# A two-layer hybrid trunk on eight cores: queues, banks, weight slots and the order of work at the seams between stages

## The chip, the cores and the metric

The kernel runs on the 8 cores of one Trainium2 chip, each with its own share of the batch and the same program. The metric is device time in microseconds (us) of the slowest core. A core has five engines with a queue each: TensorE (PE, matmuls), VectorE (DVE), ScalarE (ACT), GpSimd (POOL) and SyncE (SP). SP, ACT and POOL can issue DMAs, which 16 DMA engines of the core carry out. TensorE's clock is granted at one of two levels, 1.2 or 2.4 GHz; the profile gives the granted share of the upper one.

## The reference, cut to what matters

```python
for l in range(2):                                   # DEPTH
    sh1, sc1, g1, sh2, sc2, g2 = silu(cond) @ w_mod + b_mod
    h = rmsnorm(x) * (1 + sc1) + sh1                 # D_MODEL 1024
    zx, zg, zf, zc, zs, zgate = split(h @ w_in)
    y_a = (gelu(zg) * rglru_both_directions(dwconv4(zx))) @ lru_out
    y_b = fft2_real(zf) @ fourier_out
    y_c = silu(layernorm(dwconv31(za * sigmoid(zb)))) @ conf_out
    y_d = (bs * dwconv3(cs * xs)) @ sc_out
    x = x + g1 * (sum_i(sigmoid(zgate_i + b_gate_i) * y_i) @ w_o)
    h2 = rmsnorm(x) * (1 + sc2) + sh2
    a, v = split(dwconv3x3(h2 @ ffn_up))             # 2 x 2816 channels
    x = x + g2 * ((gelu(a) * v) @ ffn_down)
y = rmsnorm(x) * final_g
```

A core holds 1536 tokens: 512 context tokens (two sequences of 256, one-row convolutions) and 1024 latent tokens (a 16 x 64 grid).

## The kernel before, in words

Channels lie on the partitions, tokens along the free dimension, in three blocks of 512 tokens (`BLK`, b = 0 to 2). `XS` holds x in float32 as 8 channel tiles, `hT` the modulated norm in bf16. A tile of a projection is one PSUM bank of 128 x 512, filled by 8 matmuls (22 in the down projection). The 8 banks are handed out in a ring: `banks(lo, hi)` names the ring's banks, `bank()` takes the next, and PE waits until its last content was read.

Each engine has a program written out in order; an engine runs its list strictly in that order and waits on counting semaphores. What PE does sets the order:

- start: the 24 units of `w_mod` of layer 0 are spread, the first 8 (`mod` 0 to 7) come first, with `sums` of the squares of x block 0 between `mod` 5 and 6. `square` (ACT), `sums` (PE, a matmul with ones), `root` (ACT, Ln and Exp), `scaled` (DVE, x times the root, into a ring of three buffers) and `affine` (ACT, into `hT`) make a norm; `affine` needs `derive`, which needs `mod` 4 to 7.
- `zg`: 12 tiles (3 blocks x 4), with the norm of the next block between, and their gelus on ACT.
- eight steps `c` of the recurrence (`conv`, `recur`, the scans on DVE), in which ACT, DVE and PE wait for one another in turn; then `GSEQ`, the other branches and the 32 gate steps; in layer 0 the 40 remaining `mod` units follow its gate steps.
- `wo`, 24 tiles; each adds to x (DVE), and the sums of the next norm follow three tiles behind.
- the ConvFFN: `up(j, b)` makes two tiles (a and v) for 128 channels; ACT (`pada`) and DVE (`padv`) copy them into the padded buffer `PD`; SP copies `PD` twelve times per j (4 groups of 32 partitions, 3 shifts) into `RF[j % 2]`, and PE convolves from there with diagonal weights `DG`. PE runs `up(j + 2)` ahead of convolution j. Copies of j wait for convolution j - 2, `pada`/`padv` of j + 2 for the copies of j. `RF[0]` and most of `RF[1]` lie in `XS`, whose content is stored to HBM (`xD`) first; the last piece of `RF[1]` lies in weight slots 6 and 7.
- `dn`: 24 tiles of 22 matmuls, with the sums of the next norm in the middle of the tile after; x comes back from `xD` tile by tile.

Weights come as units of 128 x 2048 (float32 in HBM, bf16 in `WS`, cast by the DMA), all issued by POOL. `WS` has 8 slots. `place_units` gives each unit, in the order of use, the slot that comes free first by PE's steps; `section` issues units in that order, and the first whose slot is still in use holds back all behind it. Before the change `wo` 0 and 1 may use slots 6 and 7 alone, `wo` 2 and 3 and `up` slots 0 to 5.

SP issues everything else: the three blocks of x at the start (block 0 at once, 1 and 2 after `mod` 4 and 6), the shifted copies, the stores and loads of x, and the output.

## Time and profile before

| | |
|---|---|
| median of 3 runs (lowest, highest) | 2783.72 us (2468.36, 2787.34) |
| profiled execution: time; span of its slowest core | 2473.54 us; 2472.0 us |
| spans of the 8 cores | 2456.0 to 2472.0 us |
| PE busy | 2186.3 us, 88% of the span |
| DVE, ACT, POOL busy | 971.3, 950.3, 419.5 us (39%, 38%, 17%) |
| mean granted clock of TensorE | 0.941 |
| DMA | 340.61 MB, mean 138 GB/s |

The profile is of one execution, on the slowest core. Busy shares are averages over the stages; what a seam costs is read from the waits there.

### The profile page before, as it was taken

Reading aid. Unit: us, or ns where it says so; the run is one execution under the profiler, and the core shown is the slowest. Engines: PE = TensorE matmul, PEld = TensorE weight load, DVE = VectorE, ACT = ScalarE, POOL = GpSimd, SP = SyncE. Lnnn points to the kernel's source line nnn. Section 1 sums busy time; section 2 is a strip of 40 time slices with the busy share of each in tenths; the row PEclk is TensorE's granted clock in tenths of the full one; section 3 lists DMA queues with packets and bytes.
Section 4 is the critical chain, followed back from the end, with each engine's and each line's share of the span. In section 5 each row is a group of like instructions: output and inputs, shape, how many; then the busy total and the mean of one; then the engine's idle time right before and its main releaser. Section 6 shows DMA issues by size and latency. Waiting matters only on the chain.

```text
span 2472.0 us, 36091 instructions; the slowest of 8 cores (2456.0 to 2472.0 us)
## 1 busy us (share of the span) xinstructions
PE 2186.3 (88%) x12944; PEld 963.2 (39%) x12944; DVE 971.3 (39%) x1341; ACT 950.3 (38%) x1360; POOL 419.5 (17%) x421
## 2 busy tenths in 40 slices
PE   2487978999998989997998788799999999999797
PEld 1133323444443434443443333244444444444343
DVE  1136574135445422322122656722644442322213
ACT  2556773254222522222145666523622252222211
POOL 1123334111112011110002323500000201111000
PEclk9698978999999999998998899799999999999898
DMA  9253444765876599999443434344352459999922
GB/s 189 65 108 78 75 97 71 157 114 117 193 133 123 146 231 236 228 221 256 127 109 84 86 82 89 74 95 90 76 153 35 120 136 232 228 228 225 259 46 103
DMA packets 117253, 340.61 MB, mean 138 GB/s; under 512 B 21076, under 2 KB 21332, under 8 KB 117080
## 3 DMA queue, kind: packets, MB, share of 16 engines
q1 hardware_dynamic: 84392, 220.78, 34.7%
q0 software_dynamic: 32688, 117.52, 27.7%
q8 instruction: 109, 1.79, 0.3%
q14 instruction: 64, 0.52, 0.1%
HBM read 267.47 MB, written 25.20 MB: 118 GB/s over the span
## 4 chain that ended last, share of the span: by engine, by line
PE 72%; SPq 7%; DMA 6%; ACT 6%; issue 4%; DVE 4%; POOL 0%; DVEq 0%; ACTq 0%; POOLq 0%
PE ps L457 53%; PE ps L739 9%; SPq L1455 6%; PE ps L722 5%; PE ps L506 2%; DMA XS<-PD 2%; DMA XS<-xin 2%; ACT XS L757 1%; DMA WS<-wpack 1%; DVE R L1074 1%; DVE R L981 1%; ACT R L757 1%; PE ps L489 1%; SPq L1416 1%; ACT L757 1%
## 5 line engine op out<-in xcount | busy, mean ns | idle before, releaser
L457 PE MATMUL ps<-hT,WS 128*128 128x512 bf16 x5568 | 1282.6, 386 | 56.8 <-ACT hT L757 30.6
L457 PEld LDWEIGHTS ps<-hT,WS 128*128 128x128 bf16 x5568 | 547.0, 99 | 751.2 <-issue 134.9
L1297 POOL DMA_DIRECT2D WS<-wpack x226 | 124.6, 559 | 1454.3 <-PE ps L457 412.0
L755 ACT ACTIVATE PD<-ps 128x512 bf16<-128x512 f32 x204 | 113.9, 599 | 479.1 <-DMA XS<-PD 194.5
L457 PE MATMUL ps<-R,WS 128*128 128x512 bf16 x1152 | 284.2, 384 | 12.5 <-DMA WS<-wpack 10.8
L995 DVE CAST PD<-ps 128x512 bf16<-128x512 f32 x180 | 117.9, 689 | 429.1 <-DMA XS<-PD 166.9
L757 ACT ACTIVATE TG<-ps,dpl 128x512 f32<-128x512 f32 x192 | 132.0, 687 | 375.9 <-PE ps L457 375.8
L739 PE MATMUL ps<-R,WS 128*128 128x512 bf16 x1056 | 237.5, 381 | 0.0
L722 PE MATMUL ps<-XS,DG 96*32 96x512 bf16 x2156 | 156.6, 408 | 44.3 <-DMA XS<-PD 31.0
L991 DVE SCALAR_TENSOR_TENSOR TG<-TG,ps 128x512 f32<-128x512 f32 x144 | 99.0, 687 | 236.9 <-ACT TG L757 207.5
L457 PEld LDWEIGHTS ps<-R,WS 128*128 128x128 bf16 x1152 | 111.7, 99 | 148.9 <-issue 22.3
L739 PEld LDWEIGHTS ps<-R,WS 128*128 128x128 bf16 x1056 | 103.6, 98 | 126.9 <-issue 3.8
L757 ACT ACTIVATE TG<-ps,ppt 128x512 f32<-128x512 f32 x156 | 105.8, 689 | 109.9 <-PE ps L722 94.2
L755 ACT ACTIVATE PD<-XS 128x512 bf16<-128x512 f32 x72 | 43.0, 625 | 240.4 <-DVE XS L991 193.2
L991 DVE SCALAR_TENSOR_TENSOR R<-ps,ppt,TG 128x512 bf16<-128x512 f32 x132 | 97.5, 750 | 87.5 <-ACT TG L757 53.4
L457 PE MATMUL ps<-PD,WS 128*128 128x512 bf16 x192 | 74.6, 472 | 60.0 <-ACT R L757 19.7
L981 DVE TENSOR_TENSOR R<-R,TG 128x512 bf16<-128x512 bf16 (+1 forms) x160 | 126.1, 791 | 0.0
L722 PEld LDWEIGHTS ps<-XS,DG 96*32 96x32 bf16 x2156 | 67.0, 101 | 129.9 <-issue 80.5
L991 DVE SCALAR_TENSOR_TENSOR XS<-ps,modT,XS 128x512 f32<-128x512 f32 x48 | 36.0, 751 | 186.5 <-PE ps L739 186.5
L1304 POOL TENSOR_TENSOR DG<-ident4t,PT 96x768 bf16<-96x768 bf16 (+3 forms) x76 | 91.8, 1211 | 99.1 <-PE ps L722 98.8
L1316 POOL TENSOR_TENSOR XS<-XS 128x1536 f32<-128x1536 f32 x16 | 53.4, 3336 | 300.6 <-ACT XS L757 300.6
L757 ACT ACTIVATE R<-ps,dpl 128x512 f32<-128x512 f32 x144 | 87.4, 692 | 14.7 <-PE ps L457 14.6
(114 smaller groups left out, 1696.6 us busy)
## 6 DMA issues: line engine op xcount, KB each, us to landing
WS<-wpack POOLq DMA_DIRECT2D x218, 512.0 KB, 9.6
XS<-PD SPq DMA_DIRECT2D x462, 212.8 KB, 8.1
XS<-PD SPq DMA_DIRECT2D x256, 96.4 KB, 2.2
XS<-xD SPq DMA_DIRECT2D x24, 768.0 KB, 9.8
WS<-PD SPq DMA_DIRECT2D x66, 212.8 KB, 8.7
xD<-XS SPq DMA_DIRECT2D x6, 2048.0 KB, 8.8
XS<-XS SPq DMA_DIRECT2D x96, 101.5 KB, 2.2
XS<-PD SPq DMA_DIRECT2D x96, 96.2 KB, 5.9
```

The costliest lines, as they stand in the source:

```text
L457: ins = h.matmul(out, lhsT=a, rhs=b, start=(i == 0), stop=(i == n - 1))
L722: ins = h.matmul(gview(ps[32 * g:32 * g + 32, :], b), lhsT=dg[0:96, o:o + 32], rhs=src, start=(kr == krs[0]), stop=(kr == krs[-1]))
L739: ins = h.matmul(ps[:, :], lhsT=us[k // 8][:, 256 * (k % 8) + 128 * (m % 2):256 * (k % 8) + 128 * (m % 2) + 128], rhs=ffact[:, k, BLK[b]], ...
L755: ins = h.activation(out=out, in_=in_, func=func, scale=scale)
L757: ins = h.activation(out=out, in_=in_, func=func, bias=bias, scale=scale)
L981: h.tensor_tensor(out=out, in0=in0, in1=in1, op=op).then_inc(dve_done, tick("dve", key, gives))
L991: h.scalar_tensor_tensor(out=out, in0=in0, scalar=scalar, in1=in1, op0=op0, op1=op1).then_inc(dve_done, tick("dve", key, gives))
L995: h.tensor_copy(out=out, in_=in_).then_inc(dve_done, tick("dve", key, gives))
L1297: h.dma_start(out=WS[:, slot, 0:n], in_=wpack[state["next"]][:, 0:n]).then_inc(ws_full[slot], 16)
L1304: h.tensor_tensor(out=dgr.of((name, l, i))[0:K, 0:32 * nq].rearrange("p (a b) -> p a b", b=32), in0=ident4[0:K, 1 if name == "conf" else 0 ...
L1316: h.tensor_tensor(out=sdir[d], in0=adir[d], in1=adir[d], op=ALU.mult).then_inc(pool_done, tick("pool", ("s2", l, c, d)))
L1455: h.dma_start(out=RF[j % 2][g][32 * s:32 * s + 32, :].rearrange("p (t n) -> p t n", t=2)[:, :, 0:1702], in_=PD[32 * g:32 * g + 32, 2 * (j ...
```

## The change

All of it lies at the borders between stages; the matmuls, their number and sizes stay as they are, and so do all bytes moved.

- The blocks of x are issued by POOL, in the row of the weight units: block 0 behind `mod` 3, block 1 behind `zg` 0, block 2 behind `zg` 1.
- The squares of layer 0's first norm: channel tiles 0 to 3 on ACT, 4 to 7 on DVE. The gelus of `zg` block b come after the norm of block b + 1; its sums come two tiles earlier on PE.
- Layer 1's `zg` uses seven banks instead of five, and its last norm block is mixed with the gelus.
- `GSEQ` starts at bank 3 of its ring of eight.
- `wo` may use all slots; `up` keeps slots 0 to 5.
- At the start of the ConvFFN the copies of j = 0 and 1 are issued half by SP, half by ACT (groups 2 and 3); the store of x block 2 goes in two parts, and only the copies of j = 1 wait for the second (`x_late`).
- Three down tiles are begun between the last convolutions: 19 of 22 matmuls of two of them ahead of convolution 20, 20 of a third ahead of 21; the other products follow it. Their sums come two per tile later.
- The last block of the output is stored in four parts.

```diff
-        slots = range(8)
-        if kind == "wo" and key[2] < 2:
-            slots = (6, 7)
-        if kind == "up" or (kind == "wo" and key[2] >= 2):
-            slots = range(6)
+        slots = range(6) if kind == "up" else range(8)
         if key == (l, "up", 0):
...
+        def grid_copies(h, j, groups):
+            for g in groups:
+                for s in range(3):
+                    h.dma_start(out=RF[j % 2][g][32 * s:32 * s + 32, :].rearrange("p (t n) -> p t n", t=2)[:, :, 0:1702],
+                                in_=PD[32 * g:32 * g + 32, 2 * (j % 2):2 * (j % 2) + 2, s:s + 1702]).then_inc(ff_in[j % 2], 16)
...
-                w.wait_ge(act_done, at(("sq", which, l, b, m)))
+                if (which, l) == ("n1", 0) and m >= 4:
+                    w.wait_ge(dve_done, at(("sq", which, l, b, m)))
+                else:
+                    w.wait_ge(act_done, at(("sq", which, l, b, m)))
...
-                banks(0, 5)
+                banks(0, 7 if l else 5)
                 step("zg", l)
...
                             sums("n1", 1, 2, 7, False, True)
-                    if l == 0 and b < 2:
-                        for m in range(8):
-                            sums("n1", 0, b + 1, m, m == 0, m == 7)
+                        if l == 0 and b < 2 and i == 1:
+                            for m in range(8):
+                                sums("n1", 0, b + 1, m, m == 0, m == 7)
...
                 banks(0, 8)
+                st["i"] = 3
...
+                def down(n, k0, k1, bank_no=None):
+                    p, m, b = DN[n]
+                    if k0 == 0:
+                        bank(("dn", l, m, b), bank_no)
+                    for k in range(k0, k1):
+                        ws = weights((l, "dn", p, k // 8))
+                        w.wait_ge(dve_done, at(("fact", l, k, b)))
+                        ins = h.matmul(psr.of(("dn", l, m, b))[:, :], lhsT=ws[:, 256 * (k % 8) + 128 * (m % 2):256 * (k % 8) + 128 * (m % 2) + 128],
+                                       rhs=ffact[:, k, BLK[b]], start=(k == 0), stop=(k == 21))
+                    if k1 == 22:
+                        ins.then_inc(pe_done, tick("pe", ("dn", l, m, b)))
                 step("ff", l)
...
+                    elif j == 20:
+                        down(0, 0, 19, 0)
+                        down(1, 0, 19, 1)
+                        banks(3, 8)
+                        st["i"] = 2
+                    else:
+                        down(2, 0, 20, 2)
...
+                nx = ("n1", 1) if l == 0 else ("nf", 1)
+                step("dn", l, 0)
+                down(3, 0, 21, 3)
+                down(0, 19, 22)
+                down(1, 19, 22)
+                down(2, 20, 22)
+                down(3, 21, 22)
...
-                nx = ("n1", 1) if l == 0 else ("nf", 1)
-                for n, (p, m, b) in enumerate(DN):
+                st["i"] = 4
+                pending = [0, 1, 2, 3]
+                for n in range(4, len(DN)):
...
-                        step("dn", l, p)
-                    us = [weights((l, "dn", p, q)) for q in range(3)]
-                    w.wait_ge(dve_done, at(("fact", l, 21, b)))
-                    ps = bank(("dn", l, m, b))
-                    for k in range(22):
-                        if k == 11 and n:
-                            sm, sb_ = DN[n - 1][1:]
-                            sums(nx[0], nx[1], sb_, sm, sm == 0, sm == 7)
-                        ins = h.matmul(ps[:, :], lhsT=us[k // 8][:, 256 * (k % 8) + 128 * (m % 2):256 * (k % 8) + 128 * (m % 2) + 128],
-                                       rhs=ffact[:, k, BLK[b]], start=(k == 0), stop=(k == 21))
-                    ins.then_inc(pe_done, tick("pe", ("dn", l, m, b)))
+                        step("dn", l, n // 6)
+                    down(n, 0, 11)
+                    for i in range(min(2, len(pending))):
+                        sm, sb_ = DN[pending.pop(0)][1:]
+                        sums(nx[0], nx[1], sb_, sm, sm == 0, sm == 7)
+                    down(n, 11, 22)
+                    pending.append(n)
...
-                            through((l, "dn", p, q))
+                            through((l, "dn", n // 6, q))
...
+            for ci in range(2):
+                act(("scond",), scond[:, :, ci], pg[:, 8 + 8 * ci:16 + 8 * ci], AF.Silu)
...
-            for ci in range(2):
-                act(("scond",), scond[:, :, ci], pg[:, 8 + 8 * ci:16 + 8 * ci], AF.Silu)
-            for m in range(8):
-                square("n1", 0, 0, m)
-            root("n1", 0, 0)
...
+                for m in range(4):
+                    square("n1", 0, b, m)
+                for m in range(4, 8):
+                    sqr["n1"].take(("n1", 0, b, m))
+                root("n1", 0, b)
...
                     affine("n1", 0, b, m)
-                if b < 2:
-                    for m in range(8):
-                        square("n1", 0, b + 1, m)
+                if b:
                     for i in range(4):
-                        evac(("gelu", 0, i, b), ("zg", 0, i, b), act1[:, i, BLK[b]], same, AF.Gelu)
-                    root("n1", 0, b + 1)
+                        evac(("gelu", 0, i, b - 1), ("zg", 0, i, b - 1), act1[:, i, BLK[b - 1]], same, AF.Gelu)
             for l in range(DEPTH):
...
                             root("n1", 1, 2)
-                            for m in range(8):
-                                affine("n1", 1, 2, m)
+                        if l and (b, i) in ((0, 2), (0, 3), (1, 0), (1, 1)):
+                            k = 4 * b + i - 2
+                            affine("n1", 1, 2, 2 * k)
+                            affine("n1", 1, 2, 2 * k + 1)
...
-                for j, b in UPZ:
+                for n, (j, b) in enumerate(UPZ):
                     pada(j, b)
+                    if b == 2:
+                        w.wait_ge(act_done, at(("pada", l, j, 2)))
+                        w.wait_ge(dve_done, at(("padv", l, j, 2)))
+                        w.wait_ge(x_out, stores(("n2", l)))
+                        if j == 1:
+                            w.wait_ge(x_late, 16 * (l + 1))
+                        grid_copies(h, j, (2, 3))
                 for j in range(22):
...
-            for u in range(8):
+            def squared(b):
+                w.wait_ge(x_blk[b], 16)
+                for m in range(4, 8):
+                    key = ("n1", 0, b, m)
+                    if b:
+                        w.wait_ge(pe_done, tab.given.get(("sq", ("n1", 0, b - 1, m)), ("pe", 0))[1])
+                    tt(("sq",) + key, sqr["n1"].of(key), XS[:, m, BLK[b]], XS[:, m, BLK[b]], ALU.mult)
+            for u in range(4):
...
+            squared(0)
+            for u in range(4, 7):
+                mod_evac(0, u)
+            for m in range(3):
+                scaled("n1", 0, 0, m)
+            mod_evac(0, 7)
             derive(0, 0)
-            for b in range(3):
+            for m in range(3, 8):
+                scaled("n1", 0, 0, m)
+            for b in (1, 2):
+                squared(b)
...
+            def x_load(b):
+                h.dma_start(out=XS[:, :, BLK[b]], in_=xin[:, :, BLK[b]]).then_inc(x_blk[b], 16)
+            section("start", upto=(0, "mod", 3))
+            x_load(0)
...
             w.wait_ge(dve_done, at(("ident",)))
-            for u in range(8):
-                section("mod", u, upto=(0, "zg", 1))
+            section("mod", 1, upto=(0, "zg", 0))
+            x_load(1)
+            section("mod", 2, upto=(0, "zg", 1))
+            x_load(2)
             for l in range(DEPTH):
...
-            h.dma_start(out=XS[:, :, BLK[0]], in_=xin[:, :, BLK[0]]).then_inc(x_blk[0], 16)
...
-            for b in (1, 2):
-                w.wait_ge(pe_done, at(("mod", 0, 2 * b + 2)))
-                h.dma_start(out=XS[:, :, BLK[b]], in_=xin[:, :, BLK[b]]).then_inc(x_blk[b], 16)
...
-                for b in range(3):
+                for b in range(2):
...
+                w.wait_ge(dve_done, at(("x", "n2", l, 2, 4)))
+                h.dma_start(out=xD[2 * l][:, 0:5, BLK[2]], in_=XS[:, 0:5, BLK[2]]).then_inc(x_out, 16)
+                w.wait_ge(dve_done, at(("x", "n2", l, 2, 7)))
+                h.dma_start(out=xD[2 * l][:, 5:8, BLK[2]], in_=XS[:, 5:8, BLK[2]]).then_inc(x_late, 16)
...
                 for j in range(22):
+                    if j == 1:
+                        w.wait_ge(x_late, 16 * (l + 1))
...
-                    for g in range(4):
-                        for s in range(3):
-                            h.dma_start(out=RF[j % 2][g][32 * s:32 * s + 32, :].rearrange("p (t n) -> p t n", t=2)[:, :, 0:1702],
-                                        in_=PD[32 * g:32 * g + 32, 2 * (j % 2):2 * (j % 2) + 2, s:s + 1702]).then_inc(ff_in[j % 2], 16)
+                    grid_copies(h, j, range(4) if j >= 2 else (0, 1))
...
-            for b in range(3):
-                w.wait_ge(dve_done, at(("yout", b)))
-                h.dma_start(out=yP if b == 0 else yS[:, :, 512 * (b - 1):512 * b], in_=XS[:, :, BLK[b]]).then_inc(y_out, 16)
+            for b in range(2):
+                w.wait_ge(dve_done, at(("yout", b, 7)))
+                h.dma_start(out=yP if b == 0 else yS[:, :, 0:512], in_=XS[:, :, BLK[b]]).then_inc(y_out, 16)
+            for m in range(0, 8, 2):
+                w.wait_ge(dve_done, at(("yout", 2, m + 1)))
+                h.dma_start(out=yS[:, m:m + 2, 512:1024], in_=XS[:, m:m + 2, BLK[2]]).then_inc(y_out, 16)
...
-            w.wait_ge(y_out, 64)
+            w.wait_ge(y_out, 112)
...

```

## Rows read from the trace of the kernel before

**Rows 1.** Waits of TensorE, whole run: us in total, times, longest us.

```profile
PE ps L722 <- DMA XS<-PD: 31.0, 6, 8.8
PE ps L457 <- ACT hT L757: 30.6, 3, 12.2
...
PE ps L457 <- DVE R L991: 16.5, 2, 8.3
```

**Rows 2.** DMA queues, 8 to 32 us: packets, MB, share of 16 engines.

```profile
q0 software_dynamic: 838, 3.06, 72.8%
q1 hardware_dynamic: 828, 1.70, 28.9%
```

**Rows 3.** A stretch of 5 us (engines' busy us; clock, DMA share, GB/s last).

```profile
70.00:75.00 5.00, 1.40 (x3) 0.31 (x3) 0.00 (x0) 2.17 (x5) 0.00 (x0) 0.50 1.00 306
```

**Rows 4.** Issue to landing of the loads of x, 0 to 110 us.

```profile
DMA to landing us min/median/max: 33.9/36.9/44.3
```

**Rows 5.** Timeline of the start: start us, us, what, idle before.

```profile
44.47 1.28 ACT L757 ACT_TABLE_LOAD   x1 [0.81 <-PE ps L489]
...
47.27 5.21 DVE L981 TENSOR_TENSOR TG<-XS,PD 128x512 f32<-128x512 f32 x8 [1.44 <-ACT PD L755]
48.06 5.75 ACT L757 ACTIVATE hT<-TG,modT,der 128x512 bf16<-128x512 f32 x8 [0.89 <-DVE TG L981]
...
54.06 9.65 PE L457 MATMUL ps<-hT,WS 128*128 128x512 bf16 x32 [8.84 <-ACT hT L757]
...
72.83 4.27 ACT L755 ACTIVATE PD<-XS 128x512 bf16<-128x512 f32 x8 [19.02 <-DMA XS<-xin]
...
78.41 2.06 ACT L755 ACTIVATE R<-ps 128x512 bf16<-128x512 f32 x4
...
110.05 29.69 PE L457 MATMUL ps<-hT,WS 128*128 128x512 bf16 x128 [9.58 <-ACT hT L757]
```

**Rows 6.** Timeline, end of the recurrence of layer 0.

```profile
372.10 3.56 ACT L757 ACTIVATE R<-ps,dpl 128x512 f32<-128x512 f32 x6
...
381.75 18.49 PE L457 MATMUL ps<-hT,WS 128*128 128x512 bf16 x73 [8.25 <-DVE R L991]
...
396.84 1.88 DVE L981 TENSOR_TENSOR PD<-PD,ps 128x512 bf16<-128x512 bf16 x3
```

**Rows 7.** Timeline, first projection of layer 1.

```profile
1300.23 5.75 ACT L757 ACTIVATE hT<-TG,modT,der 128x512 bf16<-128x512 f32 x8 [0.89 <-DVE TG L981]
...
1308.04 31.46 PE L457 MATMUL ps<-hT,WS 128*128 128x512 bf16 x136 [5.99 <-ACT R L755]
```

**Rows 8.** Timeline of TensorE, output projection of layer 0.

```profile
785.89 8.96 PE L457 MATMUL ps<-R,WS 128*128 128x512 bf16 x32 [10.78 <-DMA WS<-wpack]
```

**Rows 9.** Timeline of TensorE, output projection of layer 1.

```profile
1954.49 5.77 PE L457 MATMUL ps<-R,WS 128*128 128x512 bf16 x26 [1.72 <-DVE TG L991]
```

**Rows 10.** Timeline of TensorE, first depthwise convolution, layer 0.

```profile
877.09 5.57 PE L722 MATMUL ps<-XS,DG 96*32 96x512 bf16 x56 [6.25 <-DMA XS<-PD]
```

**Rows 11.** Timeline, first copies of layer 0.

```profile
856.79 21.76 SPq L1455 DMA_DIRECT2D XS<-PD  x21
```

**Rows 12.** Waits of SP's queue, 877 to 1156 us.

```profile
SPq L225 <- PE ps L722: 2.2, 5, 0.6
```

**Rows 13.** Timeline of TensorE, end of ConvFFN, layer 0.

```profile
1150.38 5.46 PE L722 MATMUL ps<-XS,DG 96*32 96x512 bf16 x56 [7.80 <-DMA XS<-PD]
1162.41 0.61 PE L722 MATMUL ps<-XS,DG 96*32 96x512 bf16 x3 [6.56 <-DMA WS<-PD]
...
1168.51 9.03 PE L739 MATMUL ps<-R,WS 128*128 128x512 bf16 x33
```

**Rows 14.** A stretch of 4 us there, columns as in group 3.

```profile
1158.00:1162.00 4.00, 0.00 (x0) 0.00 (x0) 0.00 (x0) 0.00 (x0) 0.00 (x0) 0.55 1.03 243
```

**Rows 15.** Chain that ended last, one down tile.

```profile
1182.72 4.75 PE ps L739 x22
```

**Rows 16.** Timeline, the last stores.

```profile
2458.78 6.13 SPq L1469 DMA_DIRECT2D yS<-XS  x2
```

More of the change, by code:

```diff
@@ L341, in build_program @@
         ff_in = [sem("ff_in0"), sem("ff_in1")]
+        x_late = sem("x_late")
         bias_in, cp_in, pt_in, par_in, cs_in, x_out, y_out = (sem("bias_in"), sem("cp_in"), sem("pt_in"), sem("par_in"), sem("cs_in"), sem("x_out"),
@@ L1269, in normed @@
                             w.wait_ge(act_done, at(("rs", "nf", 1, b)))
-                            stt(("yout", b), XS[:, m, BLK[b]], XS[:, m, BLK[b]], pg[:, m:m + 1], rsr["nf"].of(("nf", 1, b)),
+                            stt(("yout", b, m), XS[:, m, BLK[b]], XS[:, m, BLK[b]], pg[:, m:m + 1], rsr["nf"].of(("nf", 1, b)),
                                 ALU.mult, ALU.mult, [rsr["nf"].k(("nf", 1, b))])
@@ L1421, in sp_program @@
                 w.wait_ge(dve_done, at(("tm", "n1", l, 2, 7)))
-                w.wait_ge(act_done, at(("sq", "n1", l, 2, 7)))
+                w.wait_ge(act_done, at(("sq", "n1", l, 2, 7 if l else 3)))
                 for i in range(2):
```

## The prediction, made before the changed kernel ran

> **What bounds the kernel now.** I read the waits of TensorE first, because PE is busy for 88% of the span and waits only at borders between stages. The largest entries [rows 1] are the places the change touches: 30.6 us in three waits for hT (the start), 31.0 us for copies in the ConvFFN (nearly all at its first and its last two convolutions), 16.5 us in two waits for a bank behind the recurrence. Next I read the timeline at each of these borders, for what ended the wait and what would be late next. Each border is costed by itself; the gains add up, since PE drives what follows. The sum is made against the profiled execution, 2473.54 us (span 2472.0). That is close to the lowest run (2468.36); the median shown, 2783.72, comes from two runs 12.7% higher, and the forecast is for an execution like the profiled one.
>
> **Start.** Between 8 and 32 us the two queues move nearly equal numbers of packets, 838 and 828 [rows 2]: a block of x, 1024 rows, advances one row for each weight packet beside it, and takes 33.9 to 44.3 us from issue to landing [rows 4], the second one until ACT's squares start at 72.83 [rows 5]. From the same rows, a unit of 144 packets (0.512 of 3.06 MB, so 5.8 units in 24 us at 72.8%) needs 3.0 us of all DMA engines; a block at 306 GB/s [rows 3] 6.9 us, and by its share beside weights (28.9% of 24 us for 0.81 of a block) 8.6. In one row, in the order of issue: four units and block 0 land at 23 to 25 us, `mod` 7 at 35 to 37, `zg` 0, block 1 at 45 to 49, `zg` 1, block 2 at 55 to 60; I add 3 us to each, because 1024 packets at 34.5 per us make 29.7 us where 36.9 were measured.
> Block 0 then no longer matters: its squares and root are done before `mod` 7, at about 39; derive and eight affines (5.75 us) [rows 5] make hT at about 46 (now 54.06). Block 1 at 50: four squares on each of two engines 2.7 us (ACT's eight take 4.27), the last sum 0.5, the root 1.5 (44.47 to 47.27 without the table load), then 6.5 from the first `scaled` to the last affine (47.27 to 53.81) [rows 5]: hT at 61.5. Block 2: ACT first runs the gelus (1.28 table load + 2.06) [rows 5], then squares 2.4, sum 0.5, root with its table load 2.8, 6.5 as before: hT at 77; with PE's own tiles in between, 78. PE starts the last four `zg` tiles at 110.05 now [rows 5], so **-32 us**, with bounds -26 (blocks at 8.6 us and 5 us late) and -36 (6.9 us and no lateness). POOL's issue of 1024 rows instead of 128 isn't in the trace; it delays only units that queue behind others for 12 us, so from 0 to 2 us, taken at 0.
> The Trainium skill, DMA: Bandwidth & Descriptors, section Issuing engine by pattern, speaks against this edit: simple loads belong on Sync, whose descriptor path is generally the faster one. By that the blocks would land no sooner on POOL's queue, which is the second rival below.
>
> **Behind the recurrence, both layers.** PE's last matmul ends at 373.5; it then waits 8.25 us for bank 0, which DVE frees late [rows 6]. By the ring, bank 3 holds the third of the six gate tiles that ACT evacuates from 372.10 on at 0.59 each, so it is free at 373.9. What is late next: the twelfth tile needs bank 6, which holds a tile of `cs` that DVE multiplies at 396.84 + 0.69, behind the scans. Eleven tiles at 8 x 0.216 us [rows 15], with 2.7 us for the low clock as now (73 matmuls in 18.49) [rows 6], end at 395.6, so the twelfth starts at 397.5 instead of 403.5: 6 us each, **-11.5** for two, with bounds -8 (the low clock lasts longer) and -14.
>
> **`zg` of layer 1.** PE waits 5.99 us for a bank [rows 7]. With seven banks it makes the eighth tile at once, and waits for the last hT block instead: root ends 0.89 us ahead of the affines at 1300.23 [rows 7], then ACT has four gelus and eight affines, 1.28 + 4 x 0.52 + 8 x 0.72 = 9.1, so 1308.5; now the first tile of that block starts one tile behind 1308.04, at about 1310. **-1**. A table load at every change between gelu and affine would make it +9 (seven more at 1.28 [rows 5]); bounds -2 and +9.
>
> **`wo` of layer 0.** PE waits 10.78 us for its weights and then runs 32 matmuls in 8.96 us, where 32 x 0.216 is 6.9 [rows 8, 15]. In the order of use, `wo` 0 now takes the slot of `mod` 22 of layer 1, freed in the last gate step; with all slots open it takes that of `mod` 19, three gate steps earlier, and `wo` 3 that of `mod` 21, one step before the end. Then the last merge on DVE is what PE waits for, as in layer 1: 1.72 us [rows 9]. 10.78 + 2.06 - 1.72: **-11** (bounds -9 and -12.5). In exchange `up` 2 and 3 are loaded behind `wo` instead of before it: two more units, 6 us of DMA, ahead of the first copies; if they reach into the copies, that is counted next.
>
> **First copies.** Convolution 0 waits 6.25 us and runs at the low clock, 56 matmuls in 5.57 us [rows 10]. Two queues issue the 12 copies in half the time. But SP, at 1.04 us per copy at first [rows 11], waited only 2.2 us for PE in the 279 us that follow [rows 12]: copies go out without a break, and the whole stage ends when the last copies land, not when PE is ready. So a PE that is earlier at convolution 0 meets the copies later on; only DMA time that lies idle at the first issue is won. ACT issues twelve copies at this place and gets `pada` (1, 2) out some 6 us later (six issues at 1.04), which holds the bank of the next `up` tile; behind it wait `up` (2) and convolution 0. The 6.25 us that PE now waits cover it; without that cover it costs 6. **-2** for both layers, bounds +4 (the two units get in the way) and -8 (PE's 6.25 us partly kept).
> What is busy all that time could be SP's issuing or the engines behind it. The Trainium skill, DMA: Bandwidth & Descriptors, section Rules for kernel authors, says that spreading DMAs over SP, ACT and GpSimd doesn't raise bandwidth, as all run on the same 16 engines. By it nothing is won here; read as issue time, the same row makes the first rival.
>
> **Last convolutions.** PE waits 7.80 us before convolution 20 and 6.56 before 21 [rows 13], with the DMA share at 1.03 [rows 14]: the copies set both. Four down tiles are 88 matmuls, 19.0 us. 38 of them (8.2 us) fill the first wait, 20 (4.3) the second; convolution 21 still starts at 1162.41, when its copies land. Hidden: 7.8 + 4.3 = 12.1 us. Then there is the clock: in the wait it fell (mean 0.55) [rows 14], and convolution 21 took 6.1 us (1162.41 to 1168.51) and the first 33 down matmuls 9.03, where 33 x 0.216 is 7.1 and half of 6.1 is 3.1 [rows 13, 15]. Four us of wait are left before convolution 21; if the clock holds over them, another 4.8. I take half of that in one layer: 14 per layer, **-28** for two, bounds -24 and -33. The new waits (for `fact` 18, for banks 0 to 2, for the first three `dn` units) find work done a whole step earlier.
>
> **Tail.** The block before the last is issued at 2458.78, the last 6.1 us later [rows 16]; 2 MB take 6.9 us [rows 3], so the four parts queue behind it: **0** (to -2).
>
> Sum: 32 + 11.5 + 1 + 11 + 2 + 28 = 85.5 us, 2473.5 - 85.5 = **2388 us**, 3.5% less. All bounds on the bad side give 54 us, all on the good side 107.
>
> **Rivals.** (1) The copies are bound by SP's issuing. Then 12 of 264 copies per layer leave SP's list; at 1.04 us each [rows 11] that is 12.5 us per layer, 25 in all instead of 2: 2365. For it: SP hardly pauses [rows 12]. Against it: the DMA share of 1.03 with a full list [rows 14].
> (2) The blocks of x land on POOL's queue as late as now, so the edit doesn't do what it says. Then the squares on two engines and the later gelus are left: block 1 at 72.83 makes hT 84.1, block 2 99.8, 10 us instead of 32: 2410. For it: no row shows x on this queue. Against it: equal packet counts [rows 2], which a single row of packets ends.
> (3) Slower: on POOL's queue, with its order kept, a block takes as long by itself as it takes now beside weights. Ten units and three blocks of 36.9 us [rows 4] then put block 2 at 146 and its hT at about 163 instead of 110: +53, which eats all but about 1 us of the other 53.5. It decides from 37 us per block on; 44.3 us, the longest seen, give +75, or 2495. Against it: 306 GB/s for x alone [rows 3].
>
> **Chances.** Forecast 0.74 (by itself 2370 to 2404), (1) 0.10, (2) 0.12, (3) 0.02, something between the forecast and no change 0.02. A measurement of this kernel can tell about 2% from no change, 49 us here; forecast, (1) and (2) all clear that: faster 0.94, same 0.04, slower 0.02. The range takes in (2) and ends at (1): 2364 to 2411.
>
> **What would show it.** Block 2's squares before 66 us and PE's last `zg` tiles at 74 to 84; the waits on DVE R at L991 gone, with a short wait on DVE PD in their place; `wo` without a wait for weights; convolution 0 still ended by a copy; two stretches of down matmuls between the last convolutions, and convolution 21 still waiting for its copies. Wrong would be: x landing beside weights as before, the copies of j = 20 and 21 landing earlier by more than convolution 0 does, or a new wait of ACT in its issues that PE feels.

## Result and the profile after

Five executions of the changed kernel took 2403.48 to 2418.45 us, median 2405.97; three of before 2468.36 to 2473.1, median 2470.62. The ratio is **0.975** (95% interval 0.9734 to 0.9766): 2.5% faster, 62 us by the ratio and 65 by the medians, where 85.5 had been forecast. The median is 18 us above the forecast, at the upper end of the range given (2364 to 2411): two of the five executions lie above that end (2411.03 and 2418.45), and so does the ratio laid on 2473.5, which gives 2411.7. Executions disturbed on one die (two more of before are) are left out of every comparison here.

The slowest core differs between the two profiled executions (2473.54 us before, 2418.45 after), so I compare the same core. The spans, after:

```profile
core 0: 2393.0 us, clock 0.955
core 1: 2402.9 us, clock 0.956
...
core 5: 2416.9 us, clock 0.946
```

Core 0 gained 79 us (2472.0 before), core 1 53.6 (2456.5). Core 5, which makes this execution the longest of the five, ran from 68 to 340 us at another clock than core 0. Columns as in [rows 3]:

```profile
68.00:340.00 272.00, 220.15 (x986) 89.62 (x984) 145.78 (x152) 174.31 (x226) 90.87 (x66) 0.88 0.41 85
...
68.00:340.00 272.00, 226.55 (x951) 89.91 (x949) 138.24 (x145) 166.78 (x220) 85.84 (x63) 0.81 0.39 79
```

The first row is core 0, the second core 5. All rows of the changed kernel below are of core 0. Its waits of PE, to be laid beside [rows 1]:

```profile
PE ps L461 <- ACT hT L789: 22.9, 4, 7.2
...
PE ps L750 <- DMA XS<-PD: 12.0, 2, 6.7
...
PE ps L496 <- ACT R L787: 11.9, 7, 5.4
...
PE ps L461 <- DVE PD L1021: 6.4, 2, 3.2
```

L461 is the old L457, L750 the old L722, L496 the sums (L489), L789 and L1021 the old L757 and L981. The copies fell from 31.0 us to 12.0, the bank behind the recurrence from 16.5 to 6.4 with another releaser, as forecast. Two entries grew by 3 us and more: `mod` units 4 to 7 now wait for weights behind block 0 of x (`PE ps L483 <- DMA WS<-wpack`, 20.8 us instead of 17.7 in all), and the sums wait 5.4 us at one place for ACT R, which had 1.7 at most.

A table by stretch shows where the time went. Each bound is the start of a certain matmul of PE (of the projections' matmuls, counted from 0, numbers 64, 815, 920, 1700, 2430, 3612, 3690, 4400, 4530 and 6100; of the convolutions', those that begin convolution 0 and 20). The values are means over the cores whose traces hold every matmul record, six before, five after (core 5 left out there, for its clock) and six in each experiment.

| stretch | before | after | change | forecast |
|---|---|---|---|---|
| start to the last four `zg` tiles | 109.6 | 81.6 | -28.0 | -32 |
| recurrence, layer 0 | 252.5 | 253.5 | +1.0 | 0 |
| behind it, to the twelfth tile | 41.7 | 36.3 | -5.4 | -5.75 |
| to the middle of the gate steps | 215.4 | 217.5 | +2.1 | 0 |
| on to the eighth tile or so of `wo` | 179.8 | 176.9 | -2.9 | -11 |
| to convolution 0 | 74.2 | 75.0 | +0.8 | -1 |
| convolutions 0 to 20 | 272.0 | 272.3 | +0.3 | 0 |
| convolution 20 to the end of `dn` | 137.0 | 122.3 | -14.7 | -14 |
| `zg`, layer 1 | 25.5 | 23.6 | -1.9 | -1 |
| recurrence, layer 1 | 238.7 | 239.1 | +0.4 | 0 |
| behind it | 50.0 | 44.6 | -5.4 | -5.75 |
| to the same place of `wo` | 380.3 | 381.8 | +1.5 | 0 |
| to convolution 0 | 59.1 | 57.7 | -1.4 | -1 |
| convolutions 0 to 20 | 272.2 | 274.3 | +2.1 | 0 |
| convolution 20 to the last matmul | 137.9 | 124.5 | -13.4 | -14 |
| the rest | 15.8 | 15.7 | -0.1 | 0 |
| sum | 2461.8 | 2397.0 | -64.8 | -85.5 |

**Start.** The rows for [rows 5]: squares of the three blocks, then what stands between block 2's squares and the last `zg` tiles.

```profile
28.03 2.19 ACT L787 ACTIVATE PD<-XS 128x512 bf16<-128x512 f32 x4 [16.90 <-DMA XS<-xin]
...
48.16 5.52 PE L461 MATMUL ps<-hT,WS 128*128 128x512 bf16 x16 [7.20 <-ACT hT L789]
...
49.87 2.19 ACT L787 ACTIVATE PD<-XS 128x512 bf16<-128x512 f32 x4 [1.97 <-DMA XS<-xin]
...
53.51 1.89 PE L496 MATMUL ps<-PD,onesb 128*128 128x512 bf16 x8
...
55.50 0.69 ACT L789 ACTIVATE PD<-ps,consts 128x512 f32<-128x512 f32 x1 [3.43 <-PE ps L496]
...
62.16 2.49 DVE L1021 TENSOR_TENSOR PD<-XS 128x512 bf16<-128x512 f32 x4
...
66.80 2.21 ACT L787 ACTIVATE PD<-XS 128x512 bf16<-128x512 f32 x4
...
69.81 1.89 PE L496 MATMUL ps<-PD,onesb 128*128 128x512 bf16 x8
...
81.28 30.19 PE L461 MATMUL ps<-hT,WS 128*128 128x512 bf16 x128 [6.12 <-ACT hT L789]
```

Block 1 landed at 49.9, where 50 had been forecast. But the sums of a block stand in PE's list behind two `zg` tiles of the block before, which run at the low clock (16 matmuls in 5.52 us from 48.16 on, where 16 take 3.62 at the full clock), so the root came at 55.5 instead of 53.2, and hT of block 2 at 81 instead of 77.

**`wo` of layer 0.** Three rows of before, which the prediction didn't use, and the same place after:

```profile
778.59 9.72 DVE L985 TENSOR_SCALAR der<-modT 128x8 f32<-128x8 f32 x1
779.41 5.99 POOL L1310 MEMSET PD<- 128x1706 bf16 x4
785.27 2.99 POOL L1304 TENSOR_TENSOR DG<-ident4t,PT 96x768 bf16<-96x768 bf16 x2
```

```profile
740.91 7.07 PE L461 MATMUL ps<-R,WS 128*128 128x512 bf16 x32 [0.15 <-ACT TG L789]
...
742.10 5.93 POOL L1368 MEMSET PD<- 128x1706 bf16 x4
...
743.00 0.17 DVE L1031 SCALAR_TENSOR_TENSOR der<-modT,ppt 128x8 f32<-128x8 f32 x1
743.39 7.53 DVE L1025 TENSOR_SCALAR der<-modT 128x8 f32<-128x8 f32 x1 [0.22 <-issue]
743.47 7.45 DVE L1031 SCALAR_TENSOR_TENSOR der<-modT,ppt 128x8 f32<-128x8 f32 x1
...
747.97 2.92 POOL L1362 TENSOR_TENSOR DG<-ident4t,PT 96x768 bf16<-96x768 bf16 x2
...
753.35 0.58 PE L496 MATMUL ps<-R,onesb 128*128 128x512 bf16 x1 [5.37 <-ACT R L787]
...
753.73 3.62 PE L461 MATMUL ps<-R,WS 128*128 128x512 bf16 x8
```

The wait for weights of [rows 8] is gone. But DVE, which must add the tiles of `wo` to x, stands in an instruction of 128 x 8 from 743.39 to 750.92, just until POOL is through at 750.89. The instruction behind it (743.47) is shown as 7.45 us long too and ends at the same time. In before DVE stood until 788.31 in the same way, under the wait for weights; POOL was through at 788.26.

**Last convolutions**, beside [rows 13]: two stretches of down matmuls, as forecast; convolution 21 waits for its copies for 3.16 us.

```profile
1104.34 8.38 PE L719 MATMUL ps<-R,WS 128*128 128x512 bf16 x38
1112.64 3.21 PE L750 MATMUL ps<-XS,DG 96*32 96x512 bf16 x56
1115.78 4.49 PE L719 MATMUL ps<-R,WS 128*128 128x512 bf16 x20
1123.43 0.40 PE L750 MATMUL ps<-XS,DG 96*32 96x512 bf16 x3 [3.16 <-DMA WS<-PD]
```

### The profile page after: what moved, and what is told of

Same layout as the page of the kernel before. It is cut to its first block, busy times and chain, and to the rows that moved or that the text cites. A ratio compares the mean times of both kernels' runs of the same rounds, so it can differ in the third digit from the quotient of the medians.

```text
span 2416.9 us, 36110 instructions; the slowest of 8 cores (2393.0 to 2416.9 us)
## 1 busy us (share of the span) xinstructions
PE 2194.4 (91%) x12944; PEld 964.5 (40%) x12944; DVE 975.8 (40%) x1353; ACT 939.0 (39%) x1345; POOL 422.5 (17%) x424
## 4 chain that ended last, share of the span: by engine, by line
PE 69%; SPq 8%; DVE 6%; ACT 6%; DMA 5%; issue 5%; POOL 0%; ACTq 0%; DVEq 0%; POOLq 0%
PE ps L461 51%; PE ps L719 8%; SPq L420 6%; PE ps L750 5%; PE ps L513 3%; DMA XS<-PD 3%; DVE R L1114 2%; DVE R L1021 2%; SPq L1477 2%; ACT XS L789 1%; DMA WS<-wpack 1%; PE ps L496 1%; ACT R L789 1%; ACT hT L789 1%; DMA XS<-XS 1%
## 5 line engine op out<-in xcount | busy, mean ns | idle before, releaser
L461 PE MATMUL ps<-hT,WS 128*128 128x512 bf16 x5568 | 1297.9, 390 | 34.7 <-ACT hT L789 23.3
L461 PEld LDWEIGHTS ps<-hT,WS 128*128 128x128 bf16 x5568 | 549.9, 100 | 740.7 <-issue 157.4
L461 PE MATMUL ps<-R,WS 128*128 128x512 bf16 x1152 | 282.2, 382 | 3.3 <-DVE TG L1031 1.7
L789 ACT ACTIVATE TG<-ps,dpl 128x512 f32<-128x512 f32 x192 | 131.9, 687 | 377.8 <-PE ps L461 377.7
L750 PE MATMUL ps<-XS,DG 96*32 96x512 bf16 x2156 | 151.5, 398 | 23.1 <-DMA XS<-PD 15.2
L461 PEld LDWEIGHTS ps<-R,WS 128*128 128x128 bf16 x1152 | 111.2, 98 | 138.6 <-issue 11.3
L789 ACT ACTIVATE TG<-ps,ppt 128x512 f32<-128x512 f32 x156 | 105.6, 689 | 108.5 <-PE ps L750 94.2
L1031 DVE SCALAR_TENSOR_TENSOR R<-ps,ppt,TG 128x512 bf16<-128x512 f32 x132 | 97.8, 750 | 85.5 <-PE ps L750 50.5
L1021 DVE TENSOR_TENSOR R<-R,TG 128x512 bf16<-128x512 bf16 (+1 forms) x160 | 126.1, 791 | 0.0
L461 PE MATMUL ps<-PD,WS 128*128 128x512 bf16 x192 | 74.3, 475 | 56.2 <-ACT R L789 19.7
L787 ACT ACTIVATE PD<-XS 128x512 bf16<-128x512 f32 x60 | 36.8, 629 | 184.8 <-DVE XS L1031 166.1
L750 PEld LDWEIGHTS ps<-XS,DG 96*32 96x32 bf16 x2156 | 65.4, 99 | 105.0 <-issue 53.5
L789 ACT ACTIVATE R<-ps,dpl 128x512 f32<-128x512 f32 x144 | 87.2, 693 | 15.0 <-PE ps L461 14.8
```

The source lines that it names most:

```text
L461: ins = h.matmul(out, lhsT=a, rhs=b, start=(i == 0), stop=(i == n - 1))
L750: ins = h.matmul(gview(ps[32 * g:32 * g + 32, :], b), lhsT=dg[0:96, o:o + 32], rhs=src, start=(kr == krs[0]), stop=(kr == krs[-1]))
L787: ins = h.activation(out=out, in_=in_, func=func, scale=scale)
L789: ins = h.activation(out=out, in_=in_, func=func, bias=bias, scale=scale)
L1021: h.tensor_tensor(out=out, in0=in0, in1=in1, op=op).then_inc(dve_done, tick("dve", key, gives))
L1031: h.scalar_tensor_tensor(out=out, in0=in0, scalar=scalar, in1=in1, op0=op0, op1=op1).then_inc(dve_done, tick("dve", key, gives))
```

## Experiments

Eleven kernels, all built on the changed one. "Span" is the mean over the eight cores in the profiled execution. The changed kernel's is 2400.0, and 2397.6 without core 5, which the table above leaves out for its clock; differences of mean spans below go by 2397.6.

| kernel | ratio to before (95%) | span |
|---|---|---|
| e1 POOL behind `der` | 0.9686 (0.9615 to 0.9757) | 2391.1 |
| e2 old slots | 0.9712 (0.9613 to 0.9811) | 2400.2 |
| e3 old slots, POOL behind `der` | 0.9718 (0.9654 to 0.9782) | 2400.0 |
| e4 x on SP | 0.9772 (0.9671 to 0.9873) | 2412.8 |
| e5 down tiles behind | 0.9828 (0.9809 to 0.9848) | 2424.3 |
| e6 no bank cycle | 0.9763 (0.9746 to 0.978) | 2403.5 |
| e7 copies on one queue | 0.9732 (0.9705 to 0.9759) | 2400.7 |
| e8 three more | 0.9641 (0.9622 to 0.966) | 2377.1 |
| e9 `der` in another form | 0.9691 (0.9659 to 0.9723) | 2389.8 |
| e10 ring alone | 0.9719 (0.9688 to 0.975) | 2392.2 |
| e11 all four | 2384.24 and 2390.2 us | 2372.3 |

By these intervals e5, e8 and e9 differ from the changed kernel (0.9734 to 0.9766). The others overlap with it, and there the rows and the stretches decide. Of the times expected, those of e5, e8 and e9 came out up to 7 us lower (2430.09 to 2431.41, 2382.78 to 2386.05 and 2395.6 to 2399.56), those of e11 higher.

### The wait at `wo`: e1, e9, e2, e3

e1 makes POOL wait ahead of its memsets:

```diff
                         w.wait_ge(cp_in, copies("sc", l, 3))
+                        w.wait_ge(dve_done, at(("der", 1, 1)))
                         zero(None, PD[:, 0, :])
```

> Theory: in layer 0 DVE's small tensor_scalar on der (128x8) stands from 743.39 to 750.8 beside POOL's memsets and diagonals (742.10 to 750.89), and that is the 5.37 us for which PE waits at the first sums behind wo. With POOL held back until der is made, the der instructions take 0.2 us each, PE's wait for ACT R falls from 5.4 to under 2 us, and with the low clock behind it the time falls by 5 to 6.5 us, from 2406 to about 2400. Rival: the wait is that for the last merge, or ACT's first square, whatever POOL does: the 5.4 us stay, and the time with them (2406).

e9 leaves POOL alone and gives `der` another form:

```diff
-                        ts(("der", l, 1), d_[:, 16:24], m_[:, 16:24], 0.5, None, ALU.mult)
+                        stt(("der", l, 1), d_[:, 16:24], m_[:, 16:24], -0.5, m_[:, 16:24], ALU.mult, ALU.add)
```

> POOL stays where the change has it, with its memsets beside der; the two tensor_scalar instructions (modT times 0.5) become scalar_tensor_tensor (modT times -0.5 plus modT, the same value). In the changed kernel scalar_tensor_tensor took 0.17 us beside POOL's memsets (743.00) and tensor_scalar 7.39 us. Theory: it is the form of DVE's instruction that can't run beside POOL; then der takes 0.2 us each, PE's wait for ACT R falls under 2 us, the stretch from the first wo tile to the 2430th group matmul falls from 23.3 to 15.4 us as in the first experiment, and the time is about 2398 to 2403. Rival: any DVE instruction with its operands in SBUF stands while POOL works, and the first experiment helped only because POOL came later: 5.4 us stay, 23 us in the stretch.

The rows of e1 (core 1) and of e9 (core 0):

```profile
746.09 0.17 DVE L1025 TENSOR_SCALAR der<-modT 128x8 f32<-128x8 f32 x1 [0.22 <-issue]
...
747.39 5.90 POOL L1368 MEMSET PD<- 128x1706 bf16 x4 [2.57 <-DVE der L1025]
...
750.51 0.38 PE L496 MATMUL ps<-R,onesb 128*128 128x512 bf16 x1
```

```profile
741.89 5.93 POOL L1368 MEMSET PD<- 128x1706 bf16 x4
...
743.18 0.17 DVE L1031 SCALAR_TENSOR_TENSOR der<-modT 128x8 f32<-128x8 f32 x1 [0.22 <-issue]
...
747.60 0.38 PE L496 MATMUL ps<-R,onesb 128*128 128x512 bf16 x1
```

In both the sums start without a wait, and the stretch that ends in `wo` falls from 176.9 to 169.2 and 169.1 us: 7.7 and 7.8, more than the 5 to 6.5 expected of e1, since the matmuls behind the wait ran at the low clock too (3.62 us for eight that take 1.89). In e9 POOL's memsets run right beside DVE. So it is the pair of POOL at work and this form of DVE's instruction that costs the time, not POOL's place by itself; the `scalar_tensor_tensor` at 743.47 of the changed kernel stood only behind the `tensor_scalar` ahead of it. The Trainium skill, SBUF — State Buffer, section Who interferes with whom, says that a VectorE instruction in a two-port mode (`tensor_scalar` can be one) and a GpSimd instruction shut each other out, whoever comes first, for the whole instruction. The trace agrees on the pair; on how long it shows more: DVE stood not for one memset (5.93 us for four) but until four memsets and two products, back to back, were all through.

e2 brings back the old slots of `wo`, e3 also has POOL behind `der`:

```diff
-        slots = range(6) if kind == "up" else range(8)
+        slots = range(8)
+        if kind == "wo" and key[2] < 2:
+            slots = (6, 7)
+        if kind == "up" or (kind == "wo" and key[2] >= 2):
+            slots = range(6)
```

> The changed kernel with the slots of wo as they were. Theory: the wait for wo's weights (6.7 to 10.8 us, by core) comes back, and DVE's standstill lies under it, so the slots by themselves are worth only 1.5 to 5.5 us: 2408 to 2411. Rival, the forecast's own figure: they are worth 9 to 12 us, 2415 to 2418.

> The slots as they were, and POOL held back behind der. Theory: the wait for wo's weights ends last at this place, so it doesn't matter that DVE is free earlier: within 2 us of the run with the old slots alone (2408 to 2411). Then each of the two edits is worth little without the other, and both together 7 to 12 us. Rival: DVE's standstill costs its 5 us by itself: 2403 to 2406.

```profile
PE ps L465 <- DMA WS<-wpack: 7.2, 1, 7.2
```

That is e2, core 1; e3 has 7.1 there, and core 0 11.1 and 11.5. This wait comes in two lengths, 6.5 to 7.2 us and 10.2 to 11.5, and the same core can have the one in e2 and the other in e3. The stretch that ends in `wo` takes 177.1 to 177.7 us with the short wait and 181.2 to 181.9 with the long one, in e2 and e3 alike (means 178.7 and 179.5, as two and three of six cores have the long one). So with the old slots, POOL behind `der` wins nothing. With the new slots it is 176.9, and 169.2 with POOL behind `der` as well. From the old slots on, the new ones alone win 0.4 us where the wait is short and 4.7 where it is long; both edits together win 8.1 and 12.4. DVE's standstill lay under the wait for weights, and with the short wait the two ended at nearly the same time. The totals of e2 and e3 don't separate them (both intervals are 1.2% wide or more), the stretches do.

### The start: e4

x is loaded from SP again, where and when it was before; all else as changed:

```diff
-            x_load(0)
 ...
+            h.dma_start(out=XS[:, :, BLK[0]], in_=xin[:, :, BLK[0]]).then_inc(x_blk[0], 16)
+            for b in (1, 2):
+                w.wait_ge(pe_done, at(("mod", 0, 2 * b + 2)))
+                h.dma_start(out=XS[:, :, BLK[b]], in_=xin[:, :, BLK[b]]).then_inc(x_blk[b], 16)
```

> The changed kernel with the three loads of x back on SP's queue, where and when they were issued before; squares on two engines and the later gelus stay. Theory: a block lands as late as before, block 2's last four zg tiles start at 100 to 104 us instead of 81, and the time is 19 to 23 us longer: 2425 to 2429. Rival: the order of squares and gelus brought the gain, not the queue: the last zg tiles start before 90 us and the time is under 2414.

Core 1 of e4:

```profile
39.68 2.19 ACT L787 ACTIVATE PD<-XS 128x512 bf16<-128x512 f32 x4 [27.66 <-DMA XS<-xin]
...
72.66 2.19 ACT L787 ACTIVATE PD<-XS 128x512 bf16<-128x512 f32 x4 [18.59 <-DMA XS<-xin]
...
101.99 10.19 PE L461 MATMUL ps<-hT,WS 128*128 128x512 bf16 x38 [6.12 <-ACT hT L789]
```

Blocks 0 and 1 are there at 39.7 and 72.7, as in before (39.39 and 72.83), and the last `zg` tiles start at 102.1 in the mean: 20.5 of the 28.0 us are the queue's, the other 7.5 the squares' and gelus'. The Trainium skill, DMA: Bandwidth & Descriptors, section Issuing engine by pattern, had simple loads belong on Sync. For block 0 the trace differs: issued by POOL at 4.3 us, in one row with the weights, it takes 23.6 us to landing, and 37.1 issued by SP at 2.45, beside them. Blocks 1 and 2 take as long by the load either way (35.7 and 41.2 us, 33.3 and 43.8 in e4); they win by their place in the row, as POOL issues them at 14.05 and 17.39, ahead of the weights that can wait, and SP behind `mod` 4 and 6, at 28.7 and 44.8.

### The last convolutions, the bank, the first copies: e5, e6, e7

e5 drops `down(0..3)` between the convolutions and runs all 24 tiles behind them, with one sum per tile again; e6 drops `st["i"] = 3`; e7 drops ACT's share of the first copies:

```diff
-                    elif j == 20:
-                        down(0, 0, 19, 0)
 ...
-                st["i"] = 3
 ...
-                        grid_copies(h, j, (2, 3))
```

> The changed kernel with all down tiles behind the last convolution again. Theory: the waits of 7 to 9 us before convolution 20 and of 5 to 6.5 us before 21 come back in both layers, with convolution 21 at the low clock, because the copies land when they land: 14 to 15 us per layer, 2433 to 2437. Rival: the early tiles take their 12.5 us from PE beside copies that land later for it, so that only the clock is won, 3 to 5 us per layer: 2412 to 2416.

```profile
PE ps L743 <- DMA XS<-PD: 29.3, 4, 8.4
...
PE ps L743 <- DMA WS<-PD: 12.3, 3, 6.3
```

(e5, core 5.) The waits are back, convolution 20 to the end of `dn` takes 137.3 instead of 122.3 us, and 138.9 instead of 124.5 in layer 1 (to the last matmul): 29.4, and 26.7 in the mean span. The term was right.

> The changed kernel with the ring behind the recurrence starting at bank 0 again. Theory: PE's wait of 8.25 us for DVE R is back in both layers, the twelfth tile doesn't wait, and the stretch is 5 to 6 us longer in each: 2416 to 2418. Rival: what follows (the scans, the gates' copies) paces this place, and the time moves by under 3 us.

```profile
PE ps L461 <- DVE R L1030: 16.5, 2, 8.3
```

(e6, core 1.) The place itself is 6.2 us longer in layer 0 (42.5) and 5.1 in layer 1 (49.7), as expected, but the mean span only 5.9. Part of the rest is in the stretch behind, up to the middle of the gate steps: 215.0 us, as in before (215.4), where the changed kernel has 217.5. So the bank cycle gives something back there; e10 finds it.

> The changed kernel with the first 24 copies issued by SP alone. Theory: two queues move convolution 0 by 1 to 3 us at most, and everything behind it by the same: 2406 to 2410, with convolution 0 still ended by a copy. Rival: SP's issuing at 1.04 us per copy sets the stage, and 12 copies more per layer on its list cost 12 us each time: 2418 to 2431.

Up to convolution 0 it is 74.5 us in layer 0 and 60.4 in layer 1 (75.0 and 57.7 with two queues), and convolutions 0 to 20 take 272.6 and 273.8. Two queues are worth 2.2 us in all, and SP's issuing doesn't set the stage: the first rival falls.

### The ring's second meeting: e10

The changed kernel, at the end of branch 1 of the gates in layer 0 (`mod` tiles, then the first tile of branch 0):

```profile
482.13 0.94 PE L483 MATMUL ps<-scond,WS 128*128 128x2 bf16 x32
...
484.14 0.23 DVE L1021 TENSOR_TENSOR modT<-ps,ppt 128x4 f32<-128x4 f32 x2
484.51 2.60 PE L461 MATMUL ps<-R,WS 128*128 128x512 bf16 x8 [1.44 <-DVE modT L1021]
486.90 2.91 PE L461 MATMUL ps<-hT,WS 128*128 128x512 bf16 x8
```

```diff
                         if s[1:] == (0, 0):
                             banks(0, 6)
+                            st["i"] = 1 if l == 0 else 0
```

> The changed kernel with one line more: where branch 0 of the gates begins in layer 0, the ring of six banks starts at bank 1 instead of 0. By count of the allocations behind the recurrence (24 + 12 + 48 + 10 = 94), the change's start at bank 3 puts the last mod tile into bank 0, the very bank that the next tile asks for; with the old start it was bank 5. Theory: PE's wait of 1.44 us at 484.51, for DVE's evacuation of that mod tile, goes, and with it the low clock behind it (2.60 and 2.91 us for 8 matmuls each instead of 1.89); the stretch that holds it falls from 76.8 us (mean of cores) to 73 to 75, the time by 2 to 3 us. Rival: the 3 us in this stretch come from the copies of XS, which are late for an earlier PE whatever the bank: no change in the stretch.

e10, core 0, the same place:

```profile
485.09 0.94 PE L483 MATMUL ps<-scond,WS 128*128 128x2 bf16 x32
485.89 1.89 PE L461 MATMUL ps<-R,WS 128*128 128x512 bf16 x8
...
487.62 1.89 PE L461 MATMUL ps<-hT,WS 128*128 128x512 bf16 x8
```

The wait is gone and the clock stays up. The stretch of the expectation (matmuls 1150 to 1400) fell from 76.8 us to 74.1, that of the table from 217.5 to 214.5. The mean span fell by 5.4, and the 2.4 us more lie in small parts over stretches with the same code. Starting the ring at bank 3 for one wait had moved every bank behind it, and some 150 us later bank 0 was the one just used.

### Three and four edits together: e8, e11

e8 has e1's edit, and:

```diff
-                        if l == 0 and b < 2 and i == 1:
+                        if l == 0 and b < 2 and i == 0:
 ...
                         down(2, 0, 20, 2)
+                        down(3, 0, 17, 3)
+                        banks(4, 8)
+                        st["i"] = 2
 ...
-                down(3, 0, 21, 3)
+                down(3, 17, 21)
```

> The changed kernel with three edits at places that don't meet: POOL behind der (as in the first experiment), the sums of a block of x behind one zg tile instead of two, and 17 matmuls of the fourth down tile in the wait before convolution 21, which then has four banks. Theory: 8 us at wo (23.3 us from the first wo tile to the 2430th group matmul become 15.4), 2 to 4 at the start (root waits for the sums, and these for PE), 3 to 4 in each layer at convolution 21 (its wait of 3.2 to 3.5 us and the low clock behind it): 2406 to about 2388. Rival: PE waits as long at the next place (convolution 21 for its copies with its tiles on fewer banks, the sums for squares), and only the 8 us of the first experiment are left: 2398.

```profile
50.96 1.97 PE L496 MATMUL ps<-PD,onesb 128*128 128x512 bf16 x8
...
77.49 12.85 PE L461 MATMUL ps<-hT,WS 128*128 128x512 bf16 x51 [4.40 <-ACT hT L792]
```

```profile
1104.11 8.16 PE L719 MATMUL ps<-R,WS 128*128 128x512 bf16 x37
1112.20 0.40 PE L753 MATMUL ps<-XS,DG 96*32 96x512 bf16 x3
```

Both fences are core 0 of e8. The last `zg` tiles start 3.1 us earlier (78.5 in the mean), the stretch that ends in `wo` is 7.5 shorter, convolution 20 to the end 4.8 and 4.9 shorter, with convolution 21 at once at the full clock. The sum is 20.3, and the mean span fell by 20.5: 2382.78 to 2386.05 us, ratio 0.9641, better than both kernels.

> The three edits of the eighth experiment and the ring at bank 1. Theory: they add up, since each acts on a wait of its own: 2385 less 2 to 3 us, 2382 to 2383. Rival: what is won at the ring is given back at wo or at the first copies: 2385.

The stretches add up but for one: `wo` takes 169.1 us and the table's stretch with the ring's wait 214.7 (217.0 in e8), while the start takes 80.1, where e8 has 78.5. The mean span is 2372.3, 4.8 less than e8's, but the time is that of the slowest core, 2384.24 in the better execution: whether e11 beats e8 in time these runs don't show.

## Why the prediction was off, step by step

**The step that failed: `wo` of layer 0**, put at -11 with "then the last merge on DVE is what PE waits for, as in layer 1: 1.72 us". Measured: -2.9 as a mean of cores, -4.5 on core 0. The wait for weights went as forecast, and the merges were done at 742.9, but behind them DVE's list holds `der`, and that stood until POOL was done; PE waited 5.37 us, at a price of 7.7 with the clock (e1, e9). Without this standstill the stretch is 10.6 us shorter than before (e1), so that the rest of the term was about right. Layer 1, which I took for the pattern, makes no `der` there: it is made in layer 0 for both layers. The rows were in the trace of before. Besides, 10.78 was core 0's wait, one of the long ones (10.0 to 11.7); cores 1, 3 and 6 waited 6.7 to 6.8.

**Start**: -28.0 for -32. Landings were as forecast (27.9, 49.8 and 58.6, from the issues at 4.3, 14.05 and 17.39 and 23.6, 35.7 and 41.2 us to landing; the forecast, with its 3 us, had 26 to 28, 48 to 52 and 58 to 63). The queue was the larger part (e4), and the second and third rivals fell. The total alone wouldn't have told: 2406 lies nearer to the second rival's 2410 than to 2388, and it is the landings that rule that rival out. The mis-sized term was the sums, 0.5 us behind the squares: in fact they stood behind two tiles at the low clock; one tile fewer gave 3.1 back (e8).

**Behind the recurrence**: -10.8 for -11.5, with a short wait on DVE PD (3.21) as forecast. Not seen: the shifted ring meets a `mod` tile's bank later, +2.1 in the stretch (e10).

**`zg` of layer 1**: -1.9 for -1. **First copies**: -0.6 at the two convolutions 0 for -2; two queues by themselves 2.2 (e7). In layer 1 the new slots of `wo` count here too: with the old ones the same stretch takes 60.3 (e2) and 59.6 us (e3) instead of 57.7, and in layer 0 74.8 and 74.7 instead of 75.0, so that the two units loaded behind `wo` cost the first copies next to nothing. **Last convolutions**: -28.1 for -28, by the forecast's own rows, and e5 undoes it. **Tail**: 0 as forecast.

The rest, +5.3 us, lies in stretches that the change doesn't touch or touches only by time: recurrences +1.4, layer 1 up to `wo` +1.5, convolutions 0 to 20 +2.4. For those between the convolutions, the runs with the same code there have 271.5 to 273.3 in layer 0 and 272.5 to 274.4 in layer 1, so that they vary by as much from one execution to the next. Layer 1 up to `wo` is 380.8 without the bank cycle (e6), and 381.0 to 381.8 in the other runs, so that the ring may have a part in its 1.5 us too; that was not tried by itself and stays open.

With the terms as measured, 2473.5 less 65 is 2408.5, where the runs have 2406.

## What to carry to other kernels

Before a wait is counted as gained, follow each engine that the next step needs past that point, in its own list, and read the durations there: an instruction of 128 x 8 that takes 9.72 us is a wait, though the profile calls it busy. Of two waits that lie over each other, removing the one that ends first wins nothing alone, and removing the other only the time by which it outlasts the first; take them in pairs. When a ring of buffers is moved for one place, count its allocations on to the next places where a short-lived tile holds one.

## What the runs showed that I hadn't expected

DVE's `tensor_scalar` on 128 x 8 took 0.17 us with no such work on POOL (e1) and 7.53 and 9.72 us with POOL in a row of memsets and products; `scalar_tensor_tensor` of the same size took 0.17 us beside the same memsets, where no `tensor_scalar` stood ahead of it.

A short wait can cost TensorE its clock. Behind a tile of `mod` and the wait of 1.44 us that e10 removed, the granted clock was 0.69, part of it at the lower of its two levels (0.5), after 1.00 in the 14 us before:

```profile
484.00:488.00 4.00, 3.49 (x11) 1.40 (x12) 0.36 (x3) 0.11 (x1) 0.96 (x2) 0.69 0.76 133
```

So the price of this wait is more than twice its length: 1.44 us of wait and 1.73 us in the 16 matmuls behind it (2.60 and 2.91 us for twice 1.89). In e10, with the same tile and no wait, the clock stayed at 1.00. It is not so for every wait: behind 1.72 us ahead of `wo` in layer 1 the matmuls ran at the full clock, in the changed kernel as in before, and what tells the two waits apart these runs don't show:

```profile
1892.08 7.07 PE L461 MATMUL ps<-R,WS 128*128 128x512 bf16 x32 [1.72 <-DVE TG L1031]
```
